# Gathering V by token, with the experts on the partitions, in place of by expert slot

## What was changed

The dot products stay as they were. `v` is now gathered by token: the partitions of a gather are the 128 experts of one token. For that, the weights and the expert numbers of a block of 128 tokens are transposed on TensorE once all of its 128 dot products are done (steps `act`, `weigh`, `turn`). A step `tokens` gathers four tokens (i, 32+i, 64+i, 96+i) and sums them with eight matmuls of 128 rows by 32 columns, four column tiles for each half of the width; the stationary operand is a 32-column window of a bed of zeros that holds the token's weights in column i (`weight_at`, filled by ScalarE four steps at a time). Block gb's sums go to one of two pairs of PSUM banks. VectorE adds no `v` rows. Early token steps have one set of four slots; late ones rotate over four sets, three of which lie where dense operands were. The list of steps before `BESIDE` holds 256 `row` steps and 30 `tokens` steps in place of 244 pairs; `PACE` is the same.

```diff
-NDG = 4
-EARLY = 244
-ON_PE = 3
-LATE = 2
-PAIR_COST = 1.5
+ROW_COST = 1.0
+TOKENS_COST = 2.0
+STRIP = 32
 def expert_steps():
+    rows = [("row", m, None, ROW_COST) for m in range(512)]
+    tokens = [("tokens", v, None, TOKENS_COST) for v in range(128)]
+    act, weigh, turn = ([(kind, gb, None, 0.2) for gb in range(4)] for kind in ("act", "weigh", "turn"))
+    finish = [("finish", gb, None, 1.0) for gb in range(4)]
+    def both(rows, tokens):
+        out = []
+        for n in range(max((len(rows) + 3) // 4, len(tokens))):
+            out += rows[4 * n:4 * n + 4] + tokens[n:n + 1]
+        return out
     steps = route_parts(0)
+    for n, part in enumerate(route_parts(1)):
+        steps += [part, rows[n]]
+    n = len(route_parts(1))
+    steps += rows[n:130] + [act[0]] + rows[130:132] + [weigh[0]] + rows[132:136] + [turn[0]]
+    steps += both(rows[136:256], tokens[0:30])
+    beside = len(steps)
+    for n, part in enumerate(route_parts(2)):
         steps.append(part)
...
+        if n > 4:
+            steps.append(tokens[27 + n])
+    n = 27 + len(route_parts(2))
+    for k, part in enumerate(route_parts(3)):
+        steps += [part] + rows[256 + 2 * k:258 + 2 * k]
+        if k % 2:
+            steps.append(tokens[n])
+            n += 1
+    m = 256 + 2 * len(route_parts(3))
+    steps += both(rows[m:m + 4 * (64 - n)], tokens[n:64]) + [finish[1]] + rows[m + 4 * (64 - n):386]
+    for gb in (2, 3):
+        r = min(128 * gb + 130, 512)
+        steps += [act[gb]] + rows[r:r + 2] + [weigh[gb]] + rows[r + 2:r + 6] + [turn[gb]]
+        steps += both(rows[r + 6:min(r + 128, 512)], tokens[32 * gb:32 * gb + 32]) + [finish[gb]]
...
+        def weight_at(v, c):
+            i = v % 32
+            at = STRIP + STRIP * (16 * (i // 4 % 2) + 4 * c + i % 4) - i
+            return BED[:, at:at + STRIP]
...
-                pe.wait_ge(*sig("dg_done").at(r))
-                pe.wait_ge(*dma(f"v_in{r % NSLOT}").at(r))
-                q, s = DG_AT[r] % NDG, NSLOT + r % NSLOT
+            def tokens_sum(v):
+                gb, i = divmod(v, 32)
+                if i == 0 and gb > 1:
+                    pe.wait_ge(*sig("acc_read").at(gb - 2))
+                pe.wait_ge(*sig("bed_filled").at(gb, i // 4))
+                pe.wait_ge(*dma(f"v_in{set_of(v)}").at(v, 3))
                 for h in range(2):
-                    t = mm(ACC[:, 512 * h:512 * h + 512], DG[:, q, :], US[:, s, 512 * h:512 * h + 512],
-                           start=n == 0, stop=n == 127)
-                t.then_inc(*sig("row_summed").by(r))
+                    for c in range(4):
+                        t = mm(ACC[gb % 2][32 * c:32 * c + 32, 512 * h:512 * h + 512], weight_at(v, c),
+                               SETS[set_of(v)][:, c, 512 * h:512 * h + 512], start=i == 0, stop=i == 31)
+                t.then_inc(*sig("tokens_summed").by(v))
...
-                        do(DG[:, i % NDG, :], I128[:, :], ACT.Copy, scale=AC[:, gb, n:n + 1]).then_inc(
-                            *sig("dg_done").by(r))
...
+            def fill(gb, q):
+                act.wait_ge(*sig("strip_set").at())
+                act.wait_ge(*sig("tile_set").at(gb))
+                before = 32 * gb + 4 * q - 5
+                if before >= 0:
+                    act.wait_ge(*sig("tokens_summed").at(before))
+                a = STRIP + 512 * (q % 2)
+                do(BED[:, a:a + 512].rearrange("p (c j s) -> p c j s", c=4, j=4)[:, :, :, 0],
+                   WT[:, :].rearrange("p (c i) -> p c i", c=4)[:, :, 4 * q:4 * q + 4], ACT.Copy).then_inc(
+                       *sig("bed_filled").by(gb, q))
...
-                    e.scalar_tensor_tensor(out=hb, in0=US[:, NSLOT + r % NSLOT, :], scalar=AC[:, gb, n:n + 1], in1=hb,
-                                           op0=ALU.mult, op1=ALU.add).then_inc(*sig("row_added").by(r))
...
+            def tokens_in(v):
+                gb, i = divmod(v, 32)
+                q = set_of(v)
+                pool.wait_ge(*sig("tile_set").at(gb))
+                if SAME_SET[v] is not None:
+                    pool.wait_ge(*sig("tokens_summed").at(SAME_SET[v]))
...
+                for c in range(4):
+                    t = 32 * c + i
+                    go(out=SETS[q][:, c, :], out_offset=None, in_=d["peer_v_2"],
+                       in_offset=bass.IndirectOffsetOnAxis(ap=IDXT[:, gb % 2, t:t + 1], axis=0)).then_inc(
+                           *dma(f"v_in{q}").by(v, c))
```

More of the change, by code:

```diff
@@ L47, in expert_steps @@
 def expert_steps():
-    pairs = iter([("pair", m, None, PAIR_COST) for m in range(528)])
-    steps = route_parts(0)
-    taken = 0
-    for part in route_parts(1):
-        steps.append(part)
[L55 to L71, removed]
+    rows = [("row", m, None, ROW_COST) for m in range(512)]
[7 more added lines that the diff above has]
+        return out
@@ new lines, in expert_steps @@
+    steps = route_parts(0)
+    for n, part in enumerate(route_parts(1)):
[5 more added lines that the diff above has]
+    for n, part in enumerate(route_parts(2)):
+        steps.append(part)
+        if n < 2:
+            steps.append(tokens[30 + n])
+        if n == 2:
+            steps += [finish[0], act[1]]
+        if n == 3:
+            steps.append(weigh[1])
+        if n == 4:
+            steps.append(turn[1])
+        if n > 4:
+            steps.append(tokens[27 + n])
@@ L74 @@
+    assert sorted(s[1] for s in steps if s[0] == "row") == list(range(512))
+    assert [s[1] for s in steps if s[0] == "tokens"] == list(range(128))
+    return steps, beside
 STEPS, BESIDE = expert_steps()
 ROUTED = {gb: STEPS.index(route_parts(gb)[-1]) for gb in range(4)}
[L76 to L85, removed]
@@ L86, with set_of @@
-DG_AT = {r: i for i, r in enumerate(ON_TENSOR)}
+LATE_TOKENS = min(s[1] for s in STEPS[BESIDE:] if s[0] == "tokens")
+def set_of(v):
+    return 0 if v < LATE_TOKENS else (v - LATE_TOKENS) % 4
+SAME_SET = {v: max((w for w in range(v) if set_of(w) == set_of(v)), default=None) for v in range(128)}
 TOGETHER = {
@@ L94 @@
     "pe_levels": "mm_level mm_cross mm_seen mm_val v_turned",
-    "pe_routing": "mm_qp mm_sub",
+    "pe_routing": "mm_qp mm_sub tile_turned",
     "act_conv": "hs_done y0_done zs_done ch_done ga_done",
@@ L101 @@
     "act_levels": "s1_done s2_done v_squared v_root mh_done",
-    "act_routing": "qp_done sc_done gw_exp",
+    "act_routing": "qp_done sc_done gw_exp tile_act",
     "act_finish": "f_squared f_root",
@@ L107 @@
     "dve_norm": "x_mean xt_done xl_done res_done",
-    "dve_set": "ss_set rs_set ssp_set lb_shifted lb_set",
+    "dve_set": "ss_set rs_set ssp_set strip_set lb_shifted lb_set",
     "dve_second": "gate_one gate_min f_made k_made sd_clear hr_done",
     "dve_levels": "sd_done q_decayed k_decayed t_joined v_mean ot_done vg_done ml_done",
-    "dve_routing": "routed indexed gw_shifted",
+    "dve_routing": "routed indexed gw_shifted tile_weighed tile_set",
     "dve_finish": "f_mean finished",
@@ L270, in two_blocks @@
         x_area = area(0)
+        VC, VD = (at(name, [128, 4, 1024], F32, x_area - 16384 * n) for name, n in (("VC", 2), ("VD", 1)))
         XH = put("XH", [128, 8, WA], R32)
@@ L293, in two_blocks @@
         US = put("US", [128, 2 * NSLOT, 1024])
[L294 to L297, removed]
+        IDX = put("IDX", [128, 2, 128], U32)
+        GW = put("GW", [128, 2, 128])
+        AC = put("AC", [128, 2, 128])
+        WT = put("WT", [128, 128])
+        IDXT = put("IDXT", [128, 2, 128], U32)
+        BED = put("BED", [128, STRIP * (STRIP + 1)])
         HM = put("HM", [16, 1024])
@@ L317, in two_blocks @@
         PS = ctx.enter_context(nc.psum_tensor("PS", [128, 8, 512], F32))
-        ACC = PS[:, 6:8, :].rearrange("p a b -> p (a b)")
+        ACC = [PS[:, a:a + 2, :].rearrange("p a b -> p (a b)") for a in (4, 6)]
+        SETS = [US[:, NSLOT:2 * NSLOT, :], RAW[:, 0:4, :], VC, VD]
         r0 = Area(r_area)
@@ L512, in experts, with turn_weights @@
                 for s in range(*span):
[L513 to L521, removed]
-                pe.wait_ge(*sig("dg_done").at(r))
-                pe.wait_ge(*dma(f"v_in{r % NSLOT}").at(r))
-                q, s = DG_AT[r] % NDG, NSLOT + r % NSLOT
+                    if STEPS[s][0] == "tokens":
+                        tokens_sum(STEPS[s][1])
+                    elif STEPS[s][0] == "turn":
+                        turn_weights(STEPS[s][1])
+            def turn_weights(gb):
+                i = bank(sig("tile_set"), gb)
+                pe.wait_ge(*dma("ident_in").at())
+                pe.wait_ge(*sig("tile_weighed").at(gb))
+                turn(PS[:, i, 0:128], AC[:, gb % 2, :], I128[:, :])
+                turn(PS[:, i, 128:256], GW[:, gb % 2, :], I128[:, :]).then_inc(*sig("tile_turned").by(gb))
+            def tokens_sum(v):
[4 more added lines that the diff above has]
+                pe.wait_ge(*dma(f"v_in{set_of(v)}").at(v, 3))
                 for h in range(2):
```

(110 more changed lines are left out.)

## The program it belongs to

```python
def block(xb):                       # 128 tokens at a time, four blocks
    ...                              # 8 heads, product keys, top 16 each: 128 experts per token
    expert = jnp.take_along_axis(cand_idx, pos, axis=-1)
    g = jax.nn.softmax(best, axis=-1)
    act = jax.nn.gelu(jnp.einsum('td,thkd->thk', xb, u[expert]), approximate=False)
    return jnp.einsum('thk,thkd->td', (g * act).astype(xb.dtype), v[expert])
```

## Baseline

| | before |
|---|---|
| time, median of 3 | 3504.57 us (3500.77 to 3505.66) |
| profiled execution, its own time | 3497.2 us |
| its span in the trace | 3495.9 us |
| TensorE matmuls busy (PE) | 2960.7 us, 85% |
| VectorE busy (DVE) | 2324.4 us, 66% |
| ScalarE busy (ACT) | 1245.1 us, 36% |
| GpSimd busy (POOL), issuing gathers | 1247.2 us, 36% |
| moved by DMA | 915.03 MB, 262 GB/s on the mean |

### Profiler output for the unedited kernel

How to read it: one execution, slowest core, us unless ns; L and a number is a source line. 1 busy time by engine, 2 the same in 40 slices (tenths; PEclk the granted TensorE clock), 3 DMA queues, 4 the chain that set the end, 5 groups by cost and what they waited for, 6 DMA issues and landing times.

```text
span 3495.9 us, 46691 instructions
## 1 busy us (share of the span) xinstructions
PE 2960.7 (85%) x18456; PEld 2378.7 (68%) x18456; DVE 2324.4 (66%) x4081; ACT 1245.1 (36%) x1952; POOL 1247.2 (36%) x1028
## 2 busy tenths in 40 slices
PE   7999889999888868998889999988877667777777
PEld 7999789989877858877778877777766222222222
DVE  5555556545557699878778877876968984444442
ACT  4434444443442434433344434344233111111111
POOL 0000000000000001566535565643426777777775
PEclk9999999999999989999989999999988899999999
DMA  5545345644543426999889988887868889999998
GB/s 182 177 156 161 119 159 163 190 153 159 164 157 107 145 92 207 348 328 343 284 296 342 369 335 330 322 290 274 295 208 285 304 307 396 408 408 376 409 409 313
DMA packets 258057, 915.03 MB, mean 262 GB/s; under 512 B 31472, under 2 KB 33168, under 8 KB 257328
## 3 DMA queue, kind: packets, MB, share of 16 engines
q0 software_dynamic: 147456, 536.94, 41.2%
q1 hardware_dynamic: 110384, 375.10, 31.9%
HBM read 897.11 MB, written 14.81 MB: 261 GB/s over the span
## 4 chain that ended last, share of the span: by engine, by line
PE 52%; DVE 20%; POOL 13%; issue 7%; ACT 4%; DMA 3%; SPq 0%; DVEq 0%; ACTq 0%
POOL US L1912 13%; PE PS L482 11%; PE PS L484 10%; PE PS L483 10%; PE PS L526 4%; DVE WL L1270 3%; PE PS L501 3%; PE PS L628 3%; PE PS L502 3%; PE PS L503 3%; DVE US L1300 2%; DMA US<-in_peer_v,IDX 2%; DVE HA L1311 1%; PE PS L599 1%; DVE SC L1348 1%
## 5 line engine op out<-in xcount | busy, mean ns | idle before, releaser
L1912 POOL DMA_INDIRECT US<-in_peer_u,IDX x512 | 636.9, 1244 | 2041.4 <-DVE GW L1408 1309.9
L482 PE MATMUL PS<-XH,WH 128*128 128x256 f32 (+1 forms) x3136 | 921.4, 294 | 62.0 <-DVE WL L1270 31.4
L526 PE MATMUL PS<-US,DG 128*128 128x512 f32 x1448 | 726.5, 628 | 265.3 <-DMA US<-in_peer_v,IDX 203.9
L483 PE MATMUL PS<-XL,WH 128*128 128x256 f32 (+1 forms) x3136 | 899.4, 287 | 0.0
L484 PE MATMUL PS<-XH,WL 128*128 128x256 f32 (+1 forms) x3136 | 899.4, 287 | 0.0
L1270 DVE TENSOR_TENSOR WL<-RAW,WH 128x1024 fp32r<-128x1024 f32 x616 | 740.3, 1217 | 114.5 <-ACT WH L858 113.0
L858 ACT ACTIVATE WH<-RAW 128x1024 fp32r<-128x1024 f32 x616 | 640.5, 1051 | 426.3 <-PE PS L503 219.7
L526 PEld LDWEIGHTS PS<-US,DG 128*128 128x128 f32 x1448 | 255.3, 195 | 683.8 <-ACT DG L892 344.0
L1912 POOL DMA_INDIRECT US<-in_peer_v,IDX x512 | 610.1, 1192 | 192.4 <-issue 146.2
L482 PEld LDWEIGHTS PS<-XH,WH 128*128 128x128 f32 x3136 | 604.0, 193 | 94.4 <-issue 40.5
L483 PEld LDWEIGHTS PS<-XL,WH 128*128 128x128 f32 x3136 | 602.8, 192 | 9.0 <-issue 9.0
(11 more groups left out here) (269 smaller groups left out, 3790.6 us busy)
## 6 DMA issues: line engine op xcount, KB each, us to landing
RAW<-in_halves SPq DMA_DIRECT2D x616, 512.0 KB, 4.5
US<-in_peer_u,IDX POOLq DMA_INDIRECT x512, 6.6
US<-in_peer_v,IDX POOLq DMA_INDIRECT x512, 6.6
HW<-in_x SPq DMA_DIRECT2D x8, 512.0 KB, 4.8
DT<-in_decay SPq DMA_DIRECT2D x16, 256.0 KB, 4.5
BV<-in_b_in SPq DMA_DIRECT2D x16, 256.0 KB, 4.2
values_seen<-VV SPq DMA_DIRECT2D x8, 512.0 KB, 2.7
rows<-HW SPq DMA_DIRECT2D x8, 512.0 KB, 4.0
```

The source lines that it names most:

```text
L482: mm(PS[:, i, 0:hi - lo], wh[:, k, cols], xh[:, k, lo:hi], start=k == 0, stop=False)
L483: mm(PS[:, i, 0:hi - lo], wh[:, k, cols], xl[:, k, lo:hi], start=False, stop=False)
L526: t = mm(ACC[:, 512 * h:512 * h + 512], DG[:, q, :], US[:, s, 512 * h:512 * h + 512], start=n == 0, stop=n == 127)
L1912: pool.e.indirect_dma_start(out=US[:, slot, :], out_offset=None, in_=d["peer_u_2"] if kind == 0 else d["peer_v_2"], in_offset=bass.Indirec ...
```

## Measured

The kernel after takes 3541.2 us (median of 4, 3534.4 to 3542.58), beside 3502.67 us for the kernel before on the same chip: ratio 1.01, 95% interval 1.0072 to 1.0128. The profiled execution took 3542.58 us, its span is 3541.3 us, 45.4 us over that of before. The forecast, 3515 us with a range of 3445 to 3585, had the direction and the range right. It put the step at 10 us over the time before, though, and 38.5 us were measured (3541.2 - 3502.67), nearly four times as much.

The account below looks back on a forecast made before the run. TensorE was taken to bound the dense stretch (1290 to 2700 us) and the DMA engines, 99% busy, the stretch from 2900 us on. The terms nearly cancelled: 3504.57 - 130 + 140 = about 3515 us, range 3445 to 3585.

Parts of the forecast that it names:

- 130 us less beside the dense work: Dense stretch from 1290 to 2700 us: about 85 us of TensorE work, 30 us of waits and 15 us for VectorE saved.
- 140 us more at the end: Last stretch, from 2900 us: 123 us for 96 more gathers plus 40 us of waits, less 13 and 10 us.
- a step for four tokens costs TensorE as much as one row did: Dense stretch: with four column tiles at once, little more than a row's 1.96 us, so 60 to 75 us for 30.
- 30 us of TensorE's waits: Dense stretch: of the 41.8 us TensorE waited before the diagonals' matmuls, about 30 us are given back.
- 15 us for VectorE's relief: Dense stretch: removing 148 sums (189.7 us) from VectorE is only partly on the path, counted as 15 us.
- 96 gathers (123 us): Last stretch: 648 instead of 552 gathers left, at 1.28 us each; the 96 more cost 123 us.
- 22 rows at the end: Last stretch: 22 rows run alone on four slots, counted within the 40 us added for waits.
- 40 us of waits: Last stretch: act, turn and a tile's first tokens without other gathers in flight, and 22 rows alone, add about 40 us.
- 23 us for lost dots and the old end at TensorE's pace: Last stretch: the routing loses ten dots (13 us) and the old drain at TensorE's pace (10 us) goes.
- the dense stretch, rid of VectorE's sums, shrinks by 180 us: Dense stretch also loses most of TensorE's 176 us idle, shrinking 180 us or more, to 3460 us; faster overall had chance 0.41.
- the column tiles run one after another: Token sums on TensorE: a step would cost some 8 us and the time pass 3600 us; held unlikely, no separate chance.

## Afterwards

### Why the prediction was right in direction and too small

**Main cause of the slower time.** The change moves gathers from beside the dense products to the end, where nothing but gathers is left and each costs about 1.28 us. A block's tokens can be gathered only after all of its 128 dot products, so 376 gathers are dealt out beside the dense work where 472 were. From the end of the dense work on, the kernel after takes 944.8 us and the one before 821.2, 123.6 us more; the dense work ends only 78.2 us earlier, and the difference is the 45.4 us by which the profiled execution is longer.

With the placing alone changed in the kernel before (376 gathers dealt out, the sums still on diagonals and VectorE, 32 of them moved from VectorE to TensorE), the time went from 3503.29 to 3547.85 us (ratio 1.0128, 1.0095 to 1.016). The whole change gave 3541.2 us, against 3502.67 (1.01, 1.0072 to 1.0128). At equal placing the new way of summing thus gains 7 us by the medians, and the intervals of the two ratios overlap. That small difference hides two larger ones: the dense work ends 30.8 us earlier with the new sums (2596.5 against 2627.3), and the end takes 21.9 us more (944.8 against 922.9). The new sums are not without worth either: with eight slots for the first 120 rows of `u` beside them the kernel took 3521.4 us, 26 us less than with the old sums at that placing. On the engines the change has what was hoped for (VectorE 177 us and TensorE 329 us less busy in all), but in the last stretch neither bounds.

**How the forecast came out.** It was the difference of two sums that nearly cancel, 130 us less beside the dense work and 140 us more at the end. Measured were 78.2 less and 123.6 more. The first is off by 51.8 us and the second by 16.4, both more than the 10 us between the sums, so that the direction came out right was in part luck; the forecast itself gave slower a chance of 0.48 and faster 0.41.

**That a step for four tokens costs TensorE as much as one row did: right.** 1.92 us for sixteen records at full clock, 1.88 us for the four of one row before. Up to the last split, TensorE's sums of `v` fell from 150.1 us (74 rows) to 64.6 us (30 steps), 85.5 us less; forecast were 85. The kernel before, and then the kernel after:

```profile
L526 PE MATMUL PS<-US,DG 128*128 128x512 f32 x296 | 150.1, 631 | 34.0 <-ACT DG L892 30.3 <-issue 2.8 <-DMA US<-in_peer_v,IDX 0.6
```

```profile
L568 PE MATMUL PS<-US,BED 128*32 128x512 f32 x480 | 64.6, 660 | 18.1 <-DMA US<-in_peer_v,IDXT 18.1
```

**That the dense stretch also gives back 30 us of TensorE's waits and 15 us for VectorE's relief: wrong, the step that failed.** The dense stretch was to shrink by 130 us and shrank by 78.2. Busy time from 1391 us to the last split, the kernel before and then the kernel after:

```profile
core 0: us, PE busy (x) PEld busy (x) DVE busy (x) ACT busy (x) POOL busy (x), PEclk, DMA share, GB/s
1391.00:2674.70 1283.70, 1142.22 (x7803) 991.93 (x7802) 1021.35 (x1578) 519.58 (x775) 639.73 (x444) 0.95 0.86 310
```

```profile
1391.00:2596.50 1205.50, 1070.24 (x8019) 948.16 (x8019) 879.25 (x1473) 472.42 (x676) 489.49 (x368) 0.94 0.82 298
```

TensorE's busy time went from 1142.2 to 1070.2 us, 72 less where 85 were counted, but its idle time only from 141.5 (1283.7 - 1142.2) to 135.3 us (1205.5 - 1070.2): 6 us, not 45. The 30.3 us of waits for diagonals are gone, and others came in their place. The waits of TensorE up to the end of the dense work, after:

```profile
PE PS L534 <- DVE WL L1311: 35.5, 11, 8.6
PE PS L582 <- DVE SS L1489: 22.3, 3, 10.9
PE PS L568 <- DMA US<-in_peer_v,IDXT: 18.1, 5, 7.0
```

(us in total, times, longest.) The first was 27.6 us before, the second 21.6, the third did not exist. One reason was not thought of: the first 140 rows of `u` now come without `v` between them and run on four slots, so the rate is set by the slots' round trip, and VectorE, which takes its work in the order of the program, waits before dot products with weight splits queued behind. The waits before dot products were 61.6 us (13.4 in the kernel before, both from 1391 to 2720 us). With eight slots for the first 120 rows they fell to 22.8 us, the dense work ended 20.6 us earlier, and the kernel took 3521.4 us. The forecast had counted this effect for 22 rows at the end, but not for those of the dense stretch.

**That the end grows by 96 gathers (123 us) and 40 us of waits, less 23 us for lost dots and the old end at TensorE's pace: right in kind, a little too large.** The end grew by 123.6 us, forecast were 140. Not 96 but 75 more gathers are issued after the last split (644 against 569), because the kernel before had issued only 455 of its 472 by then: 75 x 1.28 is 96 us. The other 27.6 us are put down to waits: GpSimd stood 34.0 us for block 1's turned indices, 11.2 us in the stretch of rows alone and 15.5 us at the last border (60.7 us in all), of which other terms give part back. Of these the traces show one, and it goes the other way: from its last gather to its end the kernel before took 15.6 us (3480.34 to 3495.9) and the kernel after 23.4 us (3517.95 to 3541.3). The split of the rest was not measured.

**The two rivals.** One was that the dense stretch, rid of VectorE's sums, shrinks by 180 us; it shrank by 78.2. The other was that the column tiles run one after another, some 8 us a step; a step took 1.92 us.

**An own theory that fell.** After the result I held that every gather brought back beside the dense work would win its 1.28 us, since GpSimd was idle for 109 us there. Turning block 1's weights beside the dense work, with two token steps, gave 3550.39 us, and eight token steps more on top of that gave 3599.31 us. With all ten, the end got 36.4 us shorter and the dense work 96.4 us longer: 32.0 us are the sums of the ten steps, and TensorE's waits for their rows grew by 60.6 us. Each round of four gathers on the one set of slots takes 13.1 us or more, and TensorE's fixed order waits for it. So the price of a gather at the end is about 1.28 us, but that of one beside the dense work depends on its slots. In the kernel before, dealing out 48 pairs fewer left 71 gathers fewer issued by the last split (384 against 455) and made the dense stretch 47.4 us shorter, 0.7 us each, with their dots and sums in it; the 40 gathers added on one set cost 96.4 us, 2.4 us each.

**What stays open.** Why VectorE's 142 us less work in the dense stretch (1021.4 to 879.3 us up to the last split) freed next to nothing of TensorE's idle time, beyond the 20 us of the slots; what share of the 27.6 us each wait has; and whether a second set of slots beside the dense work would turn the change into a gain.

### What to carry to other kernels

Before making the sums of a gather cheaper, look at which stretch bounds it: where the DMA engines are full and the gathers come every 1.28 us, their number counts and not the cost of the sums, and a form that makes them wait for a whole block moves them into that stretch. Count the gathers that are issued after the last dense product, not those that the list leaves, and take them times the interval as the least that the end grows by: 71 more gave 90.9 us by this count where 101.7 were measured, 75 more gave 96 where 123.6 were. The rest is waiting at the borders of blocks. And give gathers that stand in the fixed order of a busy engine enough slots for their round trip, or they can cost more where DMA is idle than where it is full (2.4 us against 1.28 here).

### What the runs showed of the hardware that was not expected

- Four fp32 column tiles of 128 x 32 with 512 moving columns each ran in the time of one full one of 128 x 128: 1.92 us against 1.88 us for both halves of the width.
- In the last stretch TensorE was busy 450 of 596 us before, at a granted clock of 0.99, and 263 of 741 us after, at 0.62. A step of four tokens took 1.92 us at the upper level and up to 3.64 us in that stretch, and the gathers kept their interval.
- A round of gather, landing and sum on a set of four 512 KB slots took 13.1 to 13.5 us undisturbed, 3.3 us a gather; in the last stretch, with the slots of `u` and four sets for `v` in turn, a gather was issued every 1.28 us.
